# Linear attention's levels: scores inside 32 tokens in 32x32 blocks, the wider ones in banks of their own

**Trace summary.** The page is one execution under the profiler, slowest core; times in us unless marked ns, Lnnn a source line. Parts: engine busy times, 40 slices in busy tenths (PEclk is TensorE's granted clock), DMA queues, the critical chain, the costliest instruction groups (busy, mean ns, idle before and its releaser), DMA issues. The chain is left out here.

```text
span 3868.8 us, 47663 instructions
## 1 busy us (share of the span) xinstructions
PE 3574.7 (92%) x19438; PEld 2862.0 (74%) x19438; DVE 1963.3 (51%) x3131; ACT 839.9 (22%) x1614; POOL 1426.7 (37%) x651
## 2 busy tenths in 40 slices
PE   6897988999998989878999899899999898999998
PEld 2684567888886878767887576788887576788887
DVE  5797654223436656663333367753343477753342
ACT  3212512110002233202100343522000244421001
POOL 2322043225554312124455222244455222344454
PEclk9898989999999999989999899999999999999999
DMA  5453412221113200113332221223332321223332
GB/s 174 140 162 120 151 44 66 66 61 55 66 39 98 60 7 2 66 44 87 93 98 74 75 77 49 55 76 93 98 98 66 91 57 52 61 77 98 95 96 77
DMA packets 399782, 306.17 MB, mean 79 GB/s; under 512 B 11292, under 2 KB 367334, under 8 KB 398983
## 3 DMA queue, kind: packets, MB, share of 16 engines
q1 hardware_dynamic: 397464, 302.61, 25.7%
q10 hardware_dynamic: 2095, 0.44, 0.1%
HBM read 296.73 MB, written 6.29 MB: 78 GB/s over the span
## 5 line engine op out<-in xcount | busy, mean ns | idle before, releaser
L450 POOL TENSOR_TENSOR low<-raw,high 128x1024 fp32r<-128x1024 f32 (+1 forms) x437 | 1049.7, 2402 | 1819.6 <-DVE high L356 1819.6
L519 PE MATMUL scores<-high 128*128 128x512 f32 (+1 forms) x1944 | 741.2, 381 | 74.5 <-DVE low L704 32.3
L519 PE MATMUL scores<-low,high 128*128 128x512 f32 (+1 forms) x1944 | 727.2, 374 | 0.0
L519 PE MATMUL scores<-high,low 128*128 128x512 f32 (+1 forms) x1944 | 725.7, 373 | 0.0
L356 DVE CAST high<-raw 128x1024 fp32r<-128x1024 f32 (+1 forms) x437 | 394.3, 903 | 505.9 <-PE scores L519 263.3
L519 PE MATMUL bank<-high 128*128 128x512 f32 (+1 forms) x1480 | 541.5, 366 | 0.3
L519 PE MATMUL bank<-low,high 128*128 128x512 f32 (+1 forms) x1480 | 538.8, 364 | 0.0
L519 PE MATMUL bank<-high,low 128*128 128x512 f32 (+1 forms) x1480 | 538.1, 364 | 0.0
L519 PEld LDWEIGHTS scores<-high 128*128 128x128 f32 x1944 | 375.5, 193 | 158.1 <-POOL low L450 53.8
L519 PEld LDWEIGHTS scores<-high,low 128*128 128x128 f32 x1944 | 374.7, 193 | 65.3
L519 PEld LDWEIGHTS scores<-low,high 128*128 128x128 f32 x1944 | 376.0, 193 | 61.5 <-issue 1.0
(11 more groups left out here) (633 smaller groups left out, 5065.3 us busy)
## 6 DMA issues: line engine op xcount, KB each, us to landing
raw<-in_mlp_w SPq DMA_DIRECT2D x128, 512.0 KB, 3.9
raw<-in_w_in SPq DMA_DIRECT2D x76, 512.0 KB, 3.8
ring<-in_ada_w SPq DMA_DIRECT2D x32, 1024.0 KB, 7.2
raw<-in_w_gate SPq DMA_DIRECT2D x44, 512.0 KB, 3.7
raw<-in_w_up SPq DMA_DIRECT2D x44, 512.0 KB, 3.7
raw<-in_w_down SPq DMA_DIRECT2D x40, 512.0 KB, 3.4
mix<-in_ada_w SPq DMA_DIRECT2D x16, 1024.0 KB, 6.5
raw<-in_od_w_in SPq DMA_DIRECT2D x29, 512.0 KB, 3.8
```

Source lines behind the costliest of these rows:

```text
L450: pool.tensor_tensor(tile(low, u), tile(raw, u), tile(high, u).bitcast(F32), ALU.subtract)\
L519: mm = pe.matmul(out(p), stationary, moving, start=(k0 + k == 0 and i == 0), stop=(k0 + k == job.kc - 1 and i == len(pairs) - 1))
```

**Timings so far.**

| what | value |
|---|---|
| time, median of 3 runs | 3866.73 us |
| profiled execution: time, span | 3870.64 us, 3868.8 us |
| TensorE (PE) busy | 3574.7 us, 92% of the span |
| VectorE (DVE) busy | 1963.3 us, 51% |
| ScalarE (ACT) busy | 839.9 us, 22% |
| GpSimd (POOL) busy | 1426.7 us, 37% |
| mean granted TensorE clock | 0.961 |
| levels of the first second-block layer | matmuls from 2397.9 us |
| levels of the second one | until 3381.0 us |
| 3265 to 3385 us: PE busy, DVE busy | 106.1 of 120 us, 92.2 us |
| granted clock by 25 us stretches from 3265 | 0.86, 0.86, 0.93, 1.00; then 1.00 to 3385 |

**Task.**

```python
def hgrn2_mixer(q, f_logit, i, g, lb, out_norm):
    """S_t = diag(f_t) S_{t-1} + (1-f_t) i_t^T ; o_t = S_t^T q_t"""
    log_f = jnp.logaddexp(jnp.log(lbf), jnp.log1p(-lbf) + jax.nn.log_sigmoid(f_logit))
    k = -jnp.expm1(log_f)
    ...
    bc = jnp.cumsum(to_chunks(log_f, HG_DK), axis=3)
    def step(S, inp):
        qx, kx, vx, bx = inp
        o_inter = jnp.einsum('bhck,bhkv->bhcv', qx * jnp.exp(bx), S)
        diff = bx[:, :, :, None, :] - bx[:, :, None, :, :]
        decay = jnp.exp(jnp.where(causal[:, :, None], diff, -jnp.inf))
        A = jnp.einsum('bhtk,bhsk,bhtsk->bhts', qx, kx, decay)
        o_intra = jnp.einsum('bhts,bhsv->bhtv', A, vx)
        ...
```

**Modification.** The levels are ordered 0, diagonal, 1, 2, 3, 4, then 5 and 6. The first six ("within" 32 tokens) are made as 32x32 score blocks: four for each of four chunks of 128 tokens, 16 matmuls with 32 weight columns and 32 moving columns each, in a 128x128 area of a bank that a whole unit shares (banks 2 and 3 in turn). They are copied under the mask into `inner`, 128x128 a head, and ScalarE spreads `inner` over `attn` in four copies of 32 partitions. Level 5 is made as 8 matmuls of 32 by 32 into bank 4, level 6 as 4 matmuls of 64 by 64 into bank 5; ScalarE copies both into `attn` without a mask. The decays have a ring of 6 in place of 3, and are begun a unit sooner. In `HgrnStates` the wait for the scores stands after the first transposes. The masks shrink to 32 columns a level.

```diff
+    RING, RING_E = 3, 6
+    WITHIN = (0, LEVELS, 1, 2, 3, 4)
+    WITHIN_BANKS, WIDE_BANKS = (2, 3), {5: 4, 6: 5}
+
+    def __init__(self, m, first, last, attention, pairs, q, k, b, attn, e, x, inner):
         self.m, self.first, self.last, self.attention = m, first, last, attention
         self.pairs, self.q, self.k, self.b, self.attn, self.e, self.x = pairs, q, k, b, attn, e, x
-        self.units = [(hd, lv) for hd in range(HEADS) for lv in range(LEVELS + 1)]
+        self.inner = inner
+        self.units = [(hd, lv) for hd in range(HEADS) for lv in (*self.WITHIN, 5, 6)]
...
-    def ring(self, t, a):
-        return t[:, a % self.RING, :]
+    def decays(self, a):
+        i = a % self.RING_E
+        return self.e[i // 3][:, i % 3, :]
+
+    def operands(self, a):
+        return self.x[:, a % self.RING, :]
 
     def decayed(self, a):
 
-        return a + 1 - (a + 1) // (LEVELS + 1)
-
-    def bank(self, a):
-        return self.m.bank[self.BANKS[a % len(self.BANKS)]]
+        return a + 1 - (a + LEVELS) // (LEVELS + 1)
+
+    def scores(self, a):
+
+        lv = self.units[a][1]
+        if lv not in self.WITHIN:
+            return self.m.bank[self.WIDE_BANKS[lv]][:, 0:(lv - 4) * P]
+        u = self.unit_of(a)
+        i = sum(self.units[o][1] in self.WITHIN for o in self.at(u) if o < a)
+        return self.m.bank[self.WITHIN_BANKS[u % 2]][:, i * P:(i + 1) * P]
...
+    def wait_for_bank(self, pe, a):
+        hd, lv = self.units[a]
+        if lv in self.WITHIN:
+            before = self.at(self.unit_of(a) - 2)
+            if len(before):
+                pe.wait_ge(self.placed, self.within(before[-1]))
+        elif hd:
+            pe.wait_ge(self.wide, self.wide_parts(a - LEVELS - 1))
...
     def wait_until_placed(self, pe):
-        pe.wait_ge(self.placed, HEADS * (LEVELS + 1))
+        pe.wait_ge(self.wide, 3 * HEADS)
+        pe.wait_ge(self.expanded, 4 * HEADS)
+
+    def by_chunk(self, rows, hd, t0, n):
+        return self.attn[rows, hd, :].rearrange("p (c t) -> p c t", t=P)[:, :, t0:t0 + n]
 
     def gpsimd(self, pool, u):
         if u == self.first - 1:
             pool.wait_ge(self.attention.kept, MH)
+            pool.memset(self.inner, 0.0).then_inc(self.cleared, 1)
             pool.memset(self.attn, 0.0).then_inc(self.cleared, 1)
     def place(self, dve, a):
         hd, lv = self.units[a]
-        dve.wait_ge(self.paired, a + 1)
+        if lv not in self.WITHIN:
+            return
+        dve.wait_ge(self.paired, 1 + max(o for o in self.at(self.unit_of(a)) if self.units[o][1] in self.WITHIN))
         if a:
-            dve.wait_ge(self.placed, a)
-        dve.copy_predicated(self.attn[:, hd, :].rearrange("p (c t) -> p c t", t=P),
-                            self.pairs[:, lv:lv + 1, :].broadcast_to([P, T // P, P]),
-                            self.bank(a)[:, :].rearrange("p (c t) -> p c t", t=P)).then_inc(self.placed, 1)
+            dve.wait_ge(self.placed, self.within(a) - 1)
+        i = self.WITHIN.index(lv)
+        dve.copy_predicated(self.inner[:, hd, :].rearrange("p (c t) -> p c t", t=32),
+                            self.pairs[:, i:i + 1, :].broadcast_to([P, 4, 32]),
+                            self.scores(a).rearrange("p (c t) -> p c t", t=32)).then_inc(self.placed, 1)
+
+    def raised_in(self, u):
+
+        return [*self.at(u + 1), *self.at(u + 2)] if u == self.first - 1 else self.at(u + 2) if u >= self.first else []
 
     def vector(self, dve, u):
...
-        for a in self.at(u + 1):
+        for a in self.raised_in(u):
             hd, lv = self.units[a]
             if lv < LEVELS:
                 n = 1 << lv
                 bh = self.b[:, hd, :].rearrange("p (x n) -> p x n", n=2 * n)
-                if a >= self.RING:
-                    dve.wait_ge(self.decayed_pairs, 2 * self.decayed(a - self.RING))
-                dve.tensor_tensor(self.ring(self.e, a).rearrange("p (x n) -> p x n", n=2 * n), bh,
+                if a >= self.RING_E:
+                    dve.wait_ge(self.decayed_pairs, 2 * self.decayed(a - self.RING_E))
...
+        if self.first < u <= self.last + 1:
+            units = [*self.at(u - 1), *(self.at(u) if u == self.last else ())] if u <= self.last else []
+            for a in units:
+                self.place_wide(act, a)
+            for a in [*self.at(u - 2), *(self.at(u - 1) if u == self.last + 1 else ())]:
+                self.expand(act, a)
+
+    def place_wide(self, act, a):
+        hd, lv = self.units[a]
+        if lv == 5:
+            act.wait_ge(self.paired, a + 1)
+            if hd == 0:
+                act.wait_ge(self.cleared, 2)
+            for r in (0, 64):
+                act.activation(self.by_chunk(slice(r, r + 32), hd, r + 32, 32),
+                               self.scores(a)[r:r + 32, :].rearrange("p (c t) -> p c t", t=32), ACT.Copy)\
+                    .then_inc(self.wide, 1)
+        elif lv == 6:
+            act.wait_ge(self.paired, a + 1)
+            act.activation(self.by_chunk(slice(0, 64), hd, 64, 64),
+                           self.scores(a)[0:64, :].rearrange("p (c t) -> p c t", t=64), ACT.Copy)\
+                .then_inc(self.wide, 1)
+
+    def expand(self, act, a):
+        hd, lv = self.units[a]
+        if lv == self.WITHIN[-1]:
+            act.wait_ge(self.placed, self.within(a))
+            for r in range(0, P, 32):
+                act.activation(self.by_chunk(slice(r, r + 32), hd, r, 32),
+                               self.inner[r:r + 32, hd, :].rearrange("p (c t) -> p c t", t=32), ACT.Copy)\
+                    .then_inc(self.expanded, 1)
 
     def raise_(self, act, u):
-        for a in self.at(u + 1):
+        for a in self.raised_in(u):
...
-            keys, queries = (self.ring(self.x, a),) * 2 if lv < LEVELS else (self.k[:, hd, :], self.q[:, hd, :])
-            if a >= len(self.BANKS):
-                pe.wait_ge(self.placed, a - len(self.BANKS) + 1)
+            keys, queries = (self.operands(a),) * 2 if lv < LEVELS else (self.k[:, hd, :], self.q[:, hd, :])
+            self.wait_for_bank(pe, a)
+            scores = self.scores(a)
             for c in range(4):
-                at = slice(c * P, c * P + P)
-                mm = pe.matmul(self.bank(a)[:, at], keys[:, at], queries[:, at], start=True, stop=True)
+                if lv in self.WITHIN:
+                    for r in range(0, P, 32):
+                        at = slice(c * P + r, c * P + r + 32)
+                        mm = pe.matmul(scores[r:r + 32, c * 32:c * 32 + 32], keys[:, at], queries[:, at],
+                                       start=True, stop=True)
+                elif lv == 5:
+                    for r in (0, 64):
+                        t = c * P + r
+                        mm = pe.matmul(scores[r:r + 32, c * 32:c * 32 + 32], keys[:, t:t + 32],
+                                       queries[:, t + 32:t + 64], start=True, stop=True)
+                else:
+                    t = c * P
+                    mm = pe.matmul(scores[0:64, c * 64:c * 64 + 64], keys[:, t:t + 64],
+                                   queries[:, t + 64:t + P], start=True, stop=True)
             mm.then_inc(self.paired, 1)
...
         for c in self.steps(u):
             if c == 0:
                 pe.wait_ge(self.decayed, 2 * HEADS)
-                self.levels.wait_until_placed(pe)
                 self.stored(pe, *self.projection)
             at = slice(c * P, (c + 1) * P)
             if c < 3:
@@ -3807,6 +3891,8 @@
                 tr.then_inc(self.turned, 1)
             if c:
                 pe.wait_ge(self.updated, HEADS * c)
+            else:
+                self.levels.wait_until_placed(pe)
...
-        pairs = spare[:, 0:(LEVELS + 1) * P].bitcast(I32).rearrange("p (l n) -> p l n", n=P)
+        pairs = spare[:, 0:192].bitcast(I32).rearrange("p (l n) -> p l n", n=32)
+        inner = spare[:, 192:192 + HEADS * P].rearrange("p (h n) -> p h n", h=HEADS)
...
-    levels = HgrnLevels(m, 30, 43, attention, pairs, q, f, b, part(40, 8), part(48, 6),
-                        part(54, 6))
+    levels = HgrnLevels(m, 30, 43, attention, pairs, q, f, b, part(40, 8), (part(48, 6), part(0, 6)),
+                        part(54, 6), inner)
...
-    out["c_pairs_int"] = np.stack(lev + [a == b], 1).astype(np.int32)
+    blocks = lambda x: np.concatenate([x[i:i + 32, i:i + 32] for i in range(0, P, 32)])
+    out["c_pairs_int"] = np.stack([blocks(x) for x in lev[:1] + [a == b] + lev[1:5]], 1).astype(np.int32)
```

More of the change, by code:

```diff
@@ L3553 @@
     SIGNALS = ("hgrn_cleared", "subtracted", "unsigned", "decays_raised", "decayed_pairs", "paired",
[L3554 to L3559, removed]
+               "placed", "placed_wide", "spread_out")
+    RING, RING_E = 3, 6
+    WITHIN = (0, LEVELS, 1, 2, 3, 4)
+    WITHIN_BANKS, WIDE_BANKS = (2, 3), {5: 4, 6: 5}
+    def __init__(self, m, first, last, attention, pairs, q, k, b, attn, e, x, inner):
         self.m, self.first, self.last, self.attention = m, first, last, attention
```

(56 more changed lines are left out.)

**Estimate beforehand.** TensorE was taken to set the pace, with gaps that VectorE makes. The terms, 13 + 2 - 8.4 + 2.5 = 9 us a layer, twice 18 us, gave a forecast of 3849 us, range 3825 to 3878 us.

**Outcome.** The edit saved 1.2% of the run time.

The changed kernel takes 3821.23 us (median of 4 runs, 3813.17 to 3824.16) against 3865.31 us for the kernel before beside it: the ratio is 0.9883, with a 95% interval of 0.9865 to 0.9902. That is 44 us less. The ratios of this document, which come with the intervals, differ by up to 0.1% from the quotient of the medians.

A forecast was written before the change was run, and what follows sets the result against it.

The forecast's parts named there:

- 13 us from waits: Levels' stage, a layer: 13 of the 14.8 us that level products wait for VectorE (banks, decayed keys and queries) are gained.
- 2 us from the clock: Levels' stage, a layer: about 2 us gained from a clock that stood at 0.86 to 0.93 in stretches with gaps.
- 5.9 us lost to the many small score products: TensorE, a layer: 24 levels of 32x32 blocks cost 8.4 us more; levels 5 and 6 give back about 2.5 us.
- VectorE makes the gaps: Second layer's levels: TensorE busy 106.1 of 120 us, 14.8 us waiting for VectorE, whose decay products waited 20.1 us for Exp.
- the price of a small product: Levels inside 32 tokens: 32 instructions at 48 ns each, so a level goes from 1.18 to 1.53 us.
- the nearest rows: Profile rows of 32-weight-column products to four column groups in turn: 24 started within 1.1 us, 48 ns apart, each lasting 284 ns.
- that the terms add: Levels' stage: 13 + 2 - 8.4 + 2.5 summed to 9 us gained a layer, twice 18 us.
- the small copies of ScalarE are off the path: Levels: the 28 small copies given to ScalarE cost no time, since it is half idle there.
- The small masked copies of VectorE: Levels, a layer: 32 copies taking 23.6 us become 24 of a quarter of the elements, 0.23 us each, 5.5 us.
- The other side that I had named: Small products don't overlap, come 80 ns apart: 33 us more a layer, kernel about 3905 us; chance of slower 0.18.

**Why the prediction was right in its direction and wrong in its size.**

I forecast a gain of 18 us, with 3825 us as the lower end; it was 44 us, and 3821.2 us. The sum for the levels' stage of a layer was 13 us from waits, 2 us from the clock and 5.9 us lost to the many small score products: 9 us. Measured were 22.4 and 21.4 us.

**The main cause is the decay a unit ahead.** Put into the old kernel by itself it shortened the levels' stage from 132.1 to 119.1 us in the first layer and from 131.1 to 119.1 us in the second, 25 of the 44 us by the stages of the profiled executions. The kernel took 3843.5 us, 21 us less by the medians (ratio 0.9951, 0.9934 to 0.9967). VectorE's wait for the Exp ahead of the decayed products fell from 20.5 to 0.4 us a layer. The rest came when the products and the copies were made small as well: small products on top took the stage to 114.8 us and the small masked copies with them to 109.7 us. The shares depend on the order: the small products alone, before the decays were moved, took the stage only from 132.1 to 130.8 us, and the decays on top of them took it to 114.8 us. The small products are the second cause: with TensorE's time put back into the changed kernel (three full products more at each level inside 32 tokens) the stage was 9.6 us longer, the most that they can be worth there.

**Right: VectorE makes the gaps, and its wait for the Exp was the one to remove.** The waits that I had counted, level products waiting for VectorE, went from 16.0 to 3.2 us in the first layer, 12.8 us where I had 13.

**Wrong: that nothing takes the place of those waits, and that the clock gives 2 us.** TensorE's idle time in the changed kernel's first stage is still 11.7 us: 8.5 us of waits came that the old kernel did not have, 4.9 us of them for a projection bank that VectorE empties only after it has waited for a Sigmoid of ScalarE. So the idle time fell by 4.3 us and not by 13. The granted clock was 0.95 in place of 0.94, and the matmuls of the weights took 84.5 us in place of 82.1, a loss of 2.4 us. In this ledger of one execution the gain is the score products': 4.3 - 2.4 + 20.9 = 22.8 us, for 22.4 measured. The time that they freed could be used only because the decays had been moved.

With the decays ahead alone the clock did give something. TensorE's idle time fell by 6.1 us (16.0 to 9.9), and 7.1 us came from the same matmuls running faster, at a mean granted clock of 0.99 in place of 0.94. There a microsecond less of gap was worth about two. It is no fixed price: where the idle time went on from 9.9 to 5.7 us, with the full products put back into the changed kernel, the clock stayed at 0.99 and the weights' matmuls took 80.4 us in place of 80.0.

**Wrong: the price of a small product.** This is the step that failed by most, and the one that had the wrong sign. I took 48 ns from the nearest rows, products of 32 weight columns in four column groups, and concluded that a level would go from 1.18 to 1.53 us. Those rows had 128 moving columns where the blocks have 32, and they came in three bursts of 8 with waits for ScalarE between them, so that even their own form was priced too high. In the changed kernel a level takes 0.27 us at full clock, 8 ns an instruction, where the kernel before takes 0.89 us. The form that I had priced, 32 weight columns with 128 moving ones, ran at 28 ns, 0.89 us a level, when each full product of the old kernel was cut into four such strips: the same as the full product, with the kernel at 3865.6 us. So the score products fell from 34.0 to 13.1 us a layer, a gain of 20.9 us where I had a loss of 5.9 us.

The Trainium skill, in "TensorE: Matmul & The Clock Gate", Part 3 on row and column tiling, says that products whose outputs start at different 32-partition groups run concurrently. The trace agrees: in turns over four groups the 32x32 products start 8 ns apart, and with four in a row sent to one group 23 ns apart.

**Wrong: that the terms add.** Even with the right price the sum would have missed, because VectorE's chain was nearly as long as the stage. Before, VectorE was busy 100.5 us and waited 25.5 us for ScalarE, 126.0 of 132.1 us that a faster TensorE does not shorten; for TensorE it waited 2.1 us. With small products alone the products took 15.5 us in place of 34.0 and the stage lost only 1.3 us: TensorE waited 25.0 us for VectorE in place of 16.0, and the weights' matmuls took 90.2 us in place of 82.1 at a granted clock of 0.88. Once VectorE was rid of the Exp, the same small products gained 4.3 us, and with small masked copies as well at most 9.6 us. A right price, simply added, would have forecast some 36 us a layer (15 and 20.9), far too much.

**Nearly right: the small copies of ScalarE are off the path.** ScalarE's spreading of the scores is the last thing that TensorE waits for, 1.5 us a layer. The small masked copies of VectorE took 7.1 us a layer where I had estimated 5.5, against 23.6 us before.

**The other side that I had named did not come.** Small products without overlap were to cost 80 ns each, a price that I had from no row, and make the kernel slower. With four in a row sent to one column group they cost 23 ns, and the kernel took 3832.6 us, still 0.8% below before.

What stays open: the small masked copies, the new banks, the new order of the levels and the later wait for the scores were not separated from each other, and the changed kernel was not run with its decays begun as late as before. The split between idle time and clock is read from one profiled execution of each kernel.

**What to carry to other kernels.**

Before you call an engine's idle time slack, ask whom it waits for. VectorE was busy 76% of this stage, but of its 27.6 us of waits only 2.1 us were for TensorE; 20.5 us were for ScalarE's Exp, whose input VectorE itself makes. Where two engines are both near the stage's length, shortening one alone is paid back as waits (18.5 us of TensorE time bought 1.3 us here), so undo the cross-engine wait first, then shorten both. Price a matmul form from rows with the same number of moving columns, by the distance from one group's start to the next where nothing waits between them, not by its duration nor by rows that only share its weight columns. When you count a wait as gone, look for the one that will stand behind it: here 12.8 us of waits went and 8.5 us came.

**What the runs showed of the hardware.**

- A float32 product of 32 weight and 32 moving columns took 8 ns of TensorE's time an instruction at full clock in turns over four column groups, 23 ns in one group. With 128 moving columns it was 28 ns in turns, so that four strips cost as much as one product of 128 weight columns (0.89 us for 8 instructions and for 32).
- The clock fell when TensorE had less to do behind an unchanged VectorE. The mean granted clock of the stage was 0.94 in the old kernel with full products, 0.88 in it with small ones, and 0.99 with full products and the decays ahead, which took the idle time from 16.0 to 9.9 us. The means mix its two levels, 1.2 and 2.4 GHz. The same matmuls of the weights took 82.1, 90.2 and 80.0 us.
- VectorE's subtractions took longer beside GpSimd. A 128x512 subtraction takes 0.68 us at the median. In the changed kernel one that began 0.43 us into GpSimd's lowering of weights took 2.51 us, and so ended 0.54 us after it. Both lines are from the timeline of all engines:

```profile
2436.40 2.40 POOL L450 TENSOR_TENSOR low<-raw,high 128x1024 fp32r<-128x1024 f32 x1 [4.98 <-DVE high L356]
2436.83 2.51 DVE L3659 TENSOR_TENSOR work<-b 128x512 f32<-128x512 f32 x1
```

The subtractions' mean in the first stage rose from 833 to 990 ns. A VectorE instruction that reads a matmul bank did not stretch: one of 0.69 us began at 2460.65 us, within the GpSimd instruction of 2459.59 to 2462.00 us. The Trainium skill, in "SBUF — State Buffer", section "SBUF: two separate sides", calls the port pair that VectorE and GpSimd share a lock that one instruction holds to its end while the other blocks, for a VectorE instruction with two SBUF inputs beside a GpSimd one that reads SBUF; the two lines fit it, and so does the instruction that did not stretch.
